# A longer ring of weight places and a split of one block of attention values in an eight-core decoder step

## The chip, the cores and the metric

The kernel runs on all 8 cores of one Trainium2 chip. Each core computes 64 of the 512 prompt positions and one of the 8 decode sequences, without talking to the others. The metric is device time in microseconds of the slowest core.

## The reference

Two decoder layers in float32. Each layer adds half a SwiGLU feed-forward, a mixer and half a second feed-forward; layer 0 mixes by latent attention, layer 1 by a short convolution.

```python
for i in range(DEPTH):
    xp = xp + 0.5 * swiglu(rmsnorm(xp, norm_ffn1[i]), w_ffn1_gate[i], w_ffn1_up[i], w_ffn1_down[i])
    ...
    if i % N_MIXERS == 0:
        mp, lat_p, kr_p = mla_prompt(hp, *mla_w)
        ms, lat_s, kr_s = mla_sample(hs, cache_latent, cache_krope, page_table, *mla_w)
    else:
        mp, conv_p = short_conv(hp, zero_buf, w_conv_in, conv_w, w_conv_out)
        ...
    xp = xp + mp
    xp = xp + 0.5 * swiglu(rmsnorm(xp, norm_ffn2[i]), w_ffn2_gate[i], w_ffn2_up[i], w_ffn2_down[i])
```

Sizes: width 1024, feed-forward 2816, 8 heads, latent 256, rotary key 64, 512 prompt positions, 2048 cached positions for each decode sequence.

## The kernel before

**Stages.** Stage A (to about 385 us) is the first feed-forward over all 512 positions; every core does it whole, because attention needs all of them. Stage B (to about 546 us) is attention for the core's own 66 prompt columns and its decode token (R = 67 rows). Stage C is everything after it for these 67 rows: the second feed-forward of layer 0 (`ffn_pe` 1), the first of layer 1 (`ffn_pe` 2), the convolution (`conv_pe`) and the last feed-forward (`ffn_pe` 3).

**The weight stream.** All big weights lie in HBM as one array `stream` of units of 128 x 2048 floats (1 MiB), in the order of use. SyncE (SP) loads unit after unit in `load_units` (L390), each into a place that `places()` (L161) assigns. Before a place is written again, SP waits until both halves ("pieces") of the unit in it were split (`wait_split`). A place's first use may wait for a reader of the memory beneath it (L410 to L420). SP is in order: a wait holds all later loads. Each piece is split by ScalarE (`split_hi`, L452, writes `w_hi`) and VectorE (`split_lo`, L459, writes `w_lo`), some 5 pieces (`LEAD`) ahead of TensorE, into 6 buffers; TensorE then does three products (hi x hi, lo x hi, hi x lo) for each piece, 24 matmuls of 512 columns for a unit.

**The places.** In stages B and C there are `SLOTS` = 4 places in `raw`, `raw_k` and `raw_s` (`FORE` = 2; they lie over memory of attention) and `MORE` = 6 places `raw_c`, over memory that attention uses. From unit 54 on (`C_UNIT`, the first of stage C) they form a ring of 12. The ring is this list:

```python
order = [SLOTS + MORE, first[0], SLOTS + MORE + 1, first[1]] + [SLOTS + x for x in range(MORE)] + first[2:]
```

`first` are the four places in `raw` that hold the output projection of attention (`wo`, units 50 to 53).

**End of attention.** `stage_B_pe` (L1216) runs through 21 key tiles; then come the prompt values (`values_pe`, L1099: 4 position tiles for each of 2 latent halves c and 2 head halves e, 8 matmul records of 264 columns each call), the softmax of the decode token (ScalarE `Exp` at L1459, announced by `pd_made`), the decode values (L1307, 17 tiles of 8 columns, and L1309), a turn of the result (L1312), the up-projection of values (L1319, reads `oL` and the 1 MiB `wuv` that GpSimd loads at L1653 on its own queue), and the output projection (`rows_product`, L1335, and `last_rows`, L1349). VectorE fills `oL` (L1600 for the prompt values, L1605 to L1608 for the decode values).

**The opening of a feed-forward** is the first matmul at L1747 in `opening_pe`; its last one is in `last_rows` (L1349). The three feed-forwards of stage C have the same 33 units and the same instructions, but that the last turns no rows for a next stage.

Of the kernel before, what the change touches and what calls it, by code (L numbers as in the profile page):

```python
# [31 lines left out]
P = 128  # L32
# [38 lines left out]
MORE = 6  # L71
# [89 lines left out]
def places():  # L161

    place, count, before = [], [0] * (SLOTS + MORE + FORE), [None] * (SLOTS + MORE + FORE)
    for u in range(len(UNITS)):
        if u == A_UNITS:
            before[A_SLOTS] = max(v for v in range(u) if is_mixed(UNITS[v]))
        if u < A_UNITS:
            i = u % A_SLOTS
        elif u < C_UNIT:
            i = (A_SLOTS, *((A_UNITS + x) % A_SLOTS for x in range(A_SLOTS)))[(u - A_UNITS) % SLOTS]  # L170
        else:
            first = [place[v][0] for v in range(C_UNIT - SLOTS, C_UNIT)]
            order = [SLOTS + MORE, first[0], SLOTS + MORE + 1, first[1]] + [SLOTS + x for x in range(MORE)] + first[2:]
            i = order[(u - C_UNIT) % len(order)]
        place.append((i, count[i], before[i]))
        count[i] += 1
        before[i] = u
    return place
# [17 lines left out]
def build(nc, a, out):  # L196
    ctx = ExitStack()
    AREA = 12384
    with ctx:
# [27 lines left out]
        with ExitStack() as z:  # L227
            x_own = sb("x_own", [P, KD, R], F32, z)
            st = sb("st", [P, 8, NT], F32, z)
            kv_row = sb("kv_row", [P, CL], F32, z)  # L230
            cq_row = sb("cq_row", [P, QR], F32, z)
            cosr = sb("cosr", [P, NT, RH], F32, z)
            sinr = sb("sinr", [P, NT, RH], F32, z)
            mask_r = sb("mask_r", [P, QT, NQ], F32R, z)
            acc_own = sb("acc_own", [P, P], F32, z)
            ends = KD * R + 8 * NT + CL + QR + 2 * NT * RH + QT * NQ + P
# [7 lines left out]
        cq = sb("cq", [P, QR])  # L244
        cqT_hi = sb("cqT_hi", [P, KQ, R], F32R)
        cqT_lo = sb("cqT_lo", [P, KQ, R], F32R)

        with ExitStack() as m:
            with ExitStack() as z:
                mix_t = sb("mix_t", [P, 3 * HALF], F32, z)  # L250
            g_hi = sb("g_hi", [P, max(CHUNKS), T], F32R, m)
            g_lo = sb("g_lo", [P, max(CHUNKS), T], F32R, m)
            xT = sb("xT", [P, KD, T], F32, m)
            mix_hi = sb("mix_hi", [P, 3, KH, HALF], F32R, m)
            mix_lo = sb("mix_lo", [P, 3, KH, HALF], F32R, m)
            h_hi = sb("h_hi", [P, KD, T], F32R, m)
            h_lo = sb("h_lo", [P, KD, T], F32R, m)
            acc = sb("acc", [P, T], F32, m)
# [7 lines left out]
            assert max(CHUNKS) * 2 * T + KD * T < AREA < max(CHUNKS) * 2 * T + KD * T + 6 * KH * HALF  # L266
        with ExitStack() as m:
            wuk_hi = sb("wuk_hi", [P, KC, KEYW], F32R, m)
            wuk_lo = sb("wuk_lo", [P, KC, KEYW], F32R, m)
            c_lat = sb("c_lat", [P, PAGES, CL], F32, m)  # L270
            kv_nat = sb("kv_nat", [P, NT, KVW], F32, m)
            lat = sb("lat", [P, NT, CL], F32, m)
            c_kr = sb("c_kr", [P, PAGES, ROPE], F32, m)
            ident_r = sb("ident_r", [P, P], F32R, m)
            sb("area_end", [P, AREA - 2 * KC * KEYW - PAGES * CL - NT * (KVW + CL) - PAGES * ROPE - P], F32, m)
# [9 lines left out]
            qT_n = sb("qT_n", [P, H, R], F32, m)  # L285
            qT_r = sb("qT_r", [ROPE, H, R], F32, m)
# [10 lines left out]
            latT_hi = sb("latT_hi", [P, NT, KC, P], F32R, m)  # L297
            latT_lo = sb("latT_lo", [P, NT, KC, P], F32R, m)
            krT = sb("krT", [ROPE, NT, P], F32, m)
            kr = sb("kr", [P, NT, ROPE], F32, m)  # L300
            ct_hi = sb("ct_hi", [P, 3, KC, P], F32R, m)
            ct_lo = sb("ct_lo", [P, 3, KC, P], F32R, m)
# [15 lines left out]
        with ExitStack() as m:  # L318
            raw_c = sb("raw_c", [P, MORE, UC], F32, m)
            sb("slots_end", [P, AREA - MORE * UC], F32, m)  # L320
# [8 lines left out]
            gc = sb("gc", [P, D], F32, m)  # L329
            gb = sb("gb", [P, D], F32, m)  # L330
# [896 lines left out]
        def stage_B_pe(pe):  # L1227
# [69 lines left out]
            values_pe(pe, 1, 0)  # L1297
# [4 lines left out]
            values_pe(pe, 1, 1).then_inc(pv_made, 1)  # L1302
# [6 lines left out]
            nc.tensor.matmul(ps[0:H, V_BANK, CL:CL + 1], dd[:, 2, :], ones[:, 0:1], start=True, stop=True).then_inc(pvd_made, 1)  # L1309
            pe.wait_ge(od_made, 1)  # L1310
# [48 lines left out]
        def stage_B_act(act):  # L1359
# [10 lines left out]
            nc.scalar.activation(q_sq[:, 0:QR], ps[:, CQ_BANK, :], ACT.Square, scale=own, accum_out=st[:, S_CQ, 0:1])  # L1370
# [101 lines left out]
        def stage_B_dve(dve, step):  # L1472
# [124 lines left out]
            for c in range(KC):  # L1597
                dve.wait_ge(pv_made, c + 1)
                for e in range(2):
                    ins = nc.vector.tensor_tensor(oL[:, c, e * HH:(e + 1) * HH, 0:NQ],  # L1600
                                                  ps[:, PV_BANK[2 * c + e], 0:HQ2].rearrange("p (h q) -> p h q", h=HH),
                                                  rden[:, e * HQ2:(e + 1) * HQ2].rearrange("p (h q) -> p h q", h=HH), ALU.mult)
                ins.then_inc(oL_made, 1)
# [4 lines left out]
            nc.vector.tensor_copy(oL[:, :, :, NQ], ps[:, V_BANK, 0:KC * H].rearrange("p (c h) -> p c h", c=KC)).then_inc(oL_made, 1)  # L1608
            for e in range(2):
# [341 lines left out]
        def conv_act(act):  # L1951
# [3 lines left out]
            act.wait_ge(rstd_made, n0 + 1)  # L1955

# [287 lines left out]
```

## Time and profile before

| what | value |
|---|---|
| runs | 887.88, 894.99, 890.14 us (median 890.14) |
| profiled execution, its own time | 887.54 us |
| span of its slowest core (core 5) | 886.0 us |
| spans of cores 0 to 7 | 881.2, 876.8, 881.8, 876.9, 881.6, 886.0, 882.5, 877.3 us |
| mean granted clock of cores 0 to 7 | 0.994, 1.000, 1.000, 1.000, 0.996, 0.994, 0.998, 1.000 |
| busy on core 5 | PE 96%, DVE 80%, ACT 59%, POOL 22% of the span |
| chain that ended last | PE 75%, DMA 9%, DVE 5%, ACT 5%, issue 4% |
| DMA | 176.07 MB, 199 GB/s over the span |

Times are from the start of a core's span. PE is TensorE, DVE VectorE, ACT ScalarE, POOL GpSimd, SP SyncE, which only issues transfers here. A line of kernel.py is L with its number. The granted clock is a share of 2.4 GHz: 0.50 is 1.2 GHz. The time of a run is its slowest core's; the profiled execution's time lies 1.5 us above its slowest span. PE is "busy" while matmuls overlap, so a busy PE can still be held up by short waits between them.

### The profile page before, as it was taken

How to read it: one execution, taken by the hardware profiler on the slowest of the kernel's cores; microseconds unless marked ns; L12 is line 12 of the kernel's file. 1: busy time of each engine (PE TensorE's matmuls, PEld its weight loads, DVE VectorE, ACT ScalarE, POOL GpSimd, SP SyncE). 2: the span in 40 equal slices, each digit the busy share in tenths (PEclk: the TensorE clock that was granted, in tenths of full speed). 3: DMA queues.
4: the chain of work that ended last, by engine and by line, in shares of the span. 5: the costliest groups of instructions: out<-in, count | busy, mean ns of one | idle time of the engine just before them, and what ended most of it. 6: DMA issues, size and time to landing. Idle time of an engine off the chain costs nothing.

```text
span 886.0 us, 16687 instructions; the slowest of 8 cores (876.8 to 886.0 us)
## 1 busy us (share of the span) xinstructions
PE 853.8 (96%) x5450; PEld 695.3 (78%) x5450; DVE 705.5 (80%) x816; ACT 526.8 (59%) x752; POOL 191.4 (22%) x183
## 2 busy tenths in 40 slices
PE   4999999999999999999999989999999999999996
PEld 3999999999999999996888865566756575556654
DVE  4889969959977775977565835998899998989785
ACT  4843543543553464566542516978797778788663
POOL 3554604613722450953000000000000000000000
PEclk9999999999999999999999998999999999999999
DMA  8322222223224214368112059999999999999993
GB/s 242 129 96 97 96 96 96 97 95 124 98 90 144 95 61 138 126 209 294 48 50 95 1 204 317 287 334 347 340 326 338 345 345 321 341 345 345 323 347 128
DMA packets 27887, 176.07 MB, mean 199 GB/s; under 512 B 4080, under 2 KB 4746, under 8 KB 8732
## 3 DMA queue, kind: packets, MB, share of 16 engines
q1 hardware_dynamic: 27084, 170.18, 57.2%
q0 software_dynamic: 720, 4.82, 1.5%
q8 instruction: 47, 0.77, 0.3%
q14 instruction: 36, 0.29, 0.1%
HBM read 174.63 MB, written 0.37 MB: 198 GB/s over the span
## 4 chain that ended last, share of the span: by engine, by line
PE 75%; DMA 9%; DVE 5%; ACT 5%; issue 4%; POOL 1%; SPq 0%; DVEq 0%; ACTq 0%; POOLq 0%
PE ps L494 16%; PE ps L1747 9%; PE ps L1335 7%; DMA raw_c<-in_stream 7%; PE ps L503 7%; PE ps L504 7%; PE ps L505 6%; PE ps L1053 5%; PE ps L1751 5%; PE ps L1349 3%; DVE w_lo L459 2%; ACT w_hi L452 2%; DMA raw<-in_stream 1%; PE ps L989 1%; PE ps L991 1%
## 5 line engine op out<-in xcount | busy, mean ns | idle before, releaser
L459 DVE TENSOR_TENSOR w_lo<-raw,w_hi 128x1024 fp32r<-128x1024 f32 (+2 forms) x220 | 262.8, 1212 | 49.7 <-ACT w_hi L452 47.8
L452 ACT CAST w_hi<-raw 128x1024 fp32r<-128x1024 f32 (+2 forms) x220 | 202.9, 934 | 114.3 <-PE ps L494 41.9
L459 DVE TENSOR_TENSOR w_lo<-raw_c,w_hi 128x1024 fp32r<-128x1024 f32 x114 | 133.7, 1217 | 8.9 <-ACT w_hi L452 8.3
L452 ACT CAST w_hi<-raw_c 128x1024 fp32r<-128x1024 f32 x114 | 116.3, 1049 | 25.1 <-PE ps L1751 8.6
L1747 PE MATMUL ps<-w_hi,hc_hi 128*67 128x512 f32 (+1 forms) x336 | 125.8, 379 | 2.4 <-DVE w_lo L459 2.3
L1747 PE MATMUL ps<-w_lo,hc_hi 128*67 128x512 f32 (+1 forms) x336 | 125.1, 377 | 0.0
L1751 PE MATMUL ps<-w_hi,hc_lo 128*67 128x512 f32 (+1 forms) x336 | 97.0, 378 | 0.0
L504 PE MATMUL ps<-h_lo,w_hi 128*128 128x258 f32 x304 | 86.0, 283 | 0.0
L505 PE MATMUL ps<-h_hi,w_lo 128*128 128x258 f32 x304 | 85.9, 283 | 0.0
L503 PE MATMUL ps<-h_hi,w_hi 128*128 128x258 f32 x304 | 85.8, 282 | 0.0
L1747 PEld LDWEIGHTS ps<-w_hi,hc_hi 128*67 128x67 f32 x336 | 46.2, 137 | 31.1 <-issue 6.8
L503 PE MATMUL ps<-mix_hi,w_hi 128*128 128x258 f32 x228 | 65.2, 286 | 1.9 <-DVE w_lo L459 0.8
L494 PE MATMUL ps<-g_lo,w_hi 128*128 128x258 f32 x332 | 66.8, 282 | 0.0
L494 PE MATMUL ps<-g_hi,w_lo 128*128 128x258 f32 x332 | 66.8, 282 | 0.0
L494 PE MATMUL ps<-g_hi,w_hi 128*128 128x258 f32 x332 | 66.8, 282 | 0.0
L1751 PEld LDWEIGHTS ps<-w_hi,hc_lo 128*67 128x67 f32 x336 | 45.4, 137 | 26.9
L1747 PEld LDWEIGHTS ps<-w_lo,hc_hi 128*67 128x67 f32 x336 | 46.3, 138 | 24.5
L504 PE MATMUL ps<-mix_lo,w_hi 128*128 128x258 f32 x228 | 64.4, 283 | 0.0
L505 PE MATMUL ps<-mix_hi,w_lo 128*128 128x258 f32 x228 | 64.2, 281 | 0.0
L645 POOL TENSOR_TENSOR raw<-raw 128x512 f32<-128x512 f32 x19 | 29.8, 1571 | 144.2 <-DMA raw<-in_stream 72.3
L505 PEld LDWEIGHTS ps<-h_hi,w_lo 128*128 128x128 f32 x304 | 57.5, 189 | 0.0
L503 PEld LDWEIGHTS ps<-h_hi,w_hi 128*128 128x128 f32 x304 | 57.4, 189 | 0.0
(372 smaller groups left out, 1830.4 us busy)
## 6 DMA issues: line engine op xcount, KB each, us to landing
raw<-in_stream SPq DMA_DIRECT2D x69, 1024.0 KB, 15.2
raw_c<-in_stream SPq DMA_DIRECT2D x57, 1024.0 KB, 22.2
raw_k<-in_stream SPq DMA_DIRECT2D x10, 1024.0 KB, 21.2
raw_s<-in_stream SPq DMA_DIRECT2D x10, 1024.0 KB, 21.6
raw<-in_stream SPq DMA_DIRECT2D x14, 512.0 KB, 3.7
raw<-in_stream SPq DMA_DIRECT2D x10, 640.0 KB, 3.9
xT<-in_xT SPq DMA_DIRECT2D x4, 516.0 KB, 9.5
wukT<-in_w_ukT POOLq DMA_DIRECT2D x1, 1024.0 KB, 11.0
```

The source lines that it names most:

```text
L452: nc.scalar.copy(kept(q)[0], raw_piece(q)).then_inc(hi_made, 1)
L459: nc.vector.tensor_tensor(lo, raw_piece(q), hi, ALU.subtract).then_inc(lo_made, 1)
L494: mm = nc.tensor.matmul(ps[:, b0 + b, 0:HALF], x, y[:, b * HALF:(b + 1) * HALF], start=s, stop=e)
L503: nc.tensor.matmul(o, wh, mh(k), start=fresh and k == 0, stop=False, skip_group_check=not fresh)
L504: nc.tensor.matmul(o, wh, ml(k), start=False, stop=False, skip_group_check=not fresh)
L505: mm = nc.tensor.matmul(o, wl, mh(k), start=False, stop=k == KH - 1, skip_group_check=not fresh)
L645: nc.gpsimd.tensor_tensor(half_of(0, 1), g1, u1, ALU.add)
L1053: mm = nc.tensor.matmul(ps[:, b + i, 0:w], x[:, c, :], m[:, c, i * w:(i + 1) * w], start=s, stop=last)
L1335: mm = nc.tensor.matmul(ps[0:R, b, :], x, w[:, q % NW, i * 512:(i + 1) * 512], start=first, stop=False)
L1349: mm = nc.tensor.matmul(ps[0:R, b, :], x, w[:, q % NW, i * 512:(i + 1) * 512], start=False, stop=end)
L1747: nc.tensor.matmul(ps[0:R, bank, 0:w], hc_hi[:, k, :], m, start=start, stop=False)
L1751: mm = nc.tensor.matmul(ps[0:R, bank, 0:w], hc_lo[:, k, :], piece(q, k - ks[0], w)[0], start=False, stop=k == KD - 1)
```

## The change

- `MORE` goes from 6 to 9: a ring of 15 places.
- The attention memory is laid out anew in the order of the last reader, so that the nine `raw_c` places come free one after another; each first use has its own wait.
- `raw_s` no longer lies over the mask of the scores, so it waits for the keys' rotary part and the latents (`kr_made`, `lat_made`) and not for the scores.
- The last call of `values_pe` (c = 1, e = 1) is cut in two: position tiles 0 and 1 before the decode values, tiles 2 and 3 after them. VectorE takes its multiply (`keep_values(1, 1)`) behind the decode values, and the up-projection waits for it from head 4 on.
- `gc` and `gb` of the convolution now lie over `silu_c` and `hid_c` of the feed-forwards; ScalarE waits in three places that these are read. A square whose elements nobody reads is written over `lat` and not over `q_sq`.

```diff
-MORE = 6
+MORE = 9
...
-            order = [SLOTS + MORE, first[0], SLOTS + MORE + 1, first[1]] + [SLOTS + x for x in range(MORE)] + first[2:]
+            order = [SLOTS + MORE, SLOTS + MORE + 1, SLOTS] + first[:3] + [SLOTS + x for x in range(1, MORE)] + first[3:]
...
                 elif i == SLOTS + MORE:
                     sp.wait_ge(qa_prod, 1)
                 elif i == SLOTS + MORE + 1:
+                    sp.wait_ge(kr_made, 1)
+                    sp.wait_ge(lat_made, NT)
+                elif i == SLOTS + 1:
                     sp.wait_ge(sc_prod, 2 * QT)
-                elif i == SLOTS:
+                elif i == SLOTS + 3:
                     sp.wait_ge(k_made, NKT)
-                elif i == SLOTS + 2:
+                elif i == SLOTS + 6:
                     sp.wait_ge(pvd_made, 1)
-                elif i == SLOTS + 4:
-                    sp.wait_ge(pv_made, KC)
                     sp.wait_ge(rows_out, 32)
+                elif i == SLOTS + 8:
+                    sp.wait_ge(pv_made, 3)
...
-        def values_pe(pe, c, e):
+        def values_pe(pe, c, e, tiles=range(QT)):
...
-            for i in range(QT):
+            for i in tiles:
...
-            values_pe(pe, 1, 0)
+            values_pe(pe, 1, 0).then_inc(pv_made, 1)
...
-            values_pe(pe, 1, 1).then_inc(pv_made, 1)
+            values_pe(pe, 1, 1, range(QT // 2))
...
             nc.tensor.matmul(ps[0:H, V_BANK, CL:CL + 1], dd[:, 2, :], ones[:, 0:1], start=True, stop=True).then_inc(pvd_made, 1)
+            values_pe(pe, 1, 1, range(QT // 2, QT)).then_inc(pv_made, 1)
             pe.wait_ge(od_made, 1)
...
-            pe.wait_ge(oL_made, 3)
             for h in range(H):
+                if h % HH == 0:
+                    pe.wait_ge(oL_made, 3 + h // HH)
...
-            nc.scalar.activation(q_sq[:, 0:QR], ps[:, CQ_BANK, :], ACT.Square, scale=own, accum_out=st[:, S_CQ, 0:1])
+            nc.scalar.activation(lat[:, 0:2, :].rearrange("p t c -> p (t c)"), ps[:, CQ_BANK, :], ACT.Square, scale=own,
+                                 accum_out=st[:, S_CQ, 0:1])
...
+            dve.wait_ge(pv_made, 1)
+            keep_values(0, 0)
+            keep_values(0, 1).then_inc(oL_made, 1)
+            dve.wait_ge(pv_made, 2)
+            keep_values(1, 0).then_inc(oL_made, 1)
             dve.wait_ge(pvd_made, 1)
...
             nc.vector.tensor_copy(oL[:, :, :, NQ], ps[:, V_BANK, 0:KC * H].rearrange("p (c h) -> p c h", c=KC)).then_inc(oL_made, 1)
+            dve.wait_ge(pv_made, 3)
+            keep_values(1, 1).then_inc(oL_made, 1)
...
                 if j == 5:
+                    if i == 3:
+                        act.wait_ge(u_made, 2)
...
             norm_act(act, "conv")
             act.wait_ge(rstd_made, n0 + 1)
+            act.wait_ge(hid_c_made, 2 * NBLK)
+            act.wait_ge(hid_turned, 2 * NBLK)
```

The rest of the diff moves allocations in `build` and takes out the fillers that held the areas equal.

On SP, this is what stands behind the loads of `wo` before: the first loads of stage C, one turn of the ring of 12 (`raw` here are the places of `wo`; a name in brackets is the semaphore waited for, `lo_made` that of the split).

```order
L422 DMA raw_k<-in_stream 128x2048 [waits qa_prod]
L422 DMA raw<-in_stream 128x2048 [waits lo_made]
L422 DMA raw_s<-in_stream 128x2048 [waits sc_prod]
L422 DMA raw<-in_stream 128x2048 [waits lo_made]
L422 DMA raw_c<-in_stream 128x2048 [waits k_made]
L422 DMA raw_c<-in_stream 128x2048
L422 DMA raw_c<-in_stream 128x2048 [waits pvd_made]
L422 DMA raw_c<-in_stream 128x2048
L422 DMA raw_c<-in_stream 128x2048 [waits pv_made,rows_out]
L422 DMA raw_c<-in_stream 128x2048
L422 DMA raw<-in_stream 128x2048 [waits lo_made] x2
```

The same place on SP after the change, one turn of the ring of 15:

```order
L420 DMA raw_k<-in_stream 128x2048 [waits qa_prod]
L420 DMA raw_s<-in_stream 128x2048 [waits kr_made,lat_made]
L420 DMA raw_c<-in_stream 128x2048
L420 DMA raw<-in_stream 128x2048 [waits lo_made] x3
L420 DMA raw_c<-in_stream 128x2048 [waits sc_prod]
L420 DMA raw_c<-in_stream 128x2048
L420 DMA raw_c<-in_stream 128x2048 [waits k_made]
L420 DMA raw_c<-in_stream 128x2048 x2
L420 DMA raw_c<-in_stream 128x2048 [waits pvd_made,rows_out]
L420 DMA raw_c<-in_stream 128x2048
L420 DMA raw_c<-in_stream 128x2048 [waits pv_made]
L420 DMA raw<-in_stream 128x2048 [waits lo_made]
```

Eight loads stand ahead of the wait for the last key (`k_made`), where four stood; eleven ahead of the wait for the decode values (`pvd_made`), where six stood.

On PE, the end of attention before, from the softmax of the decode token to the up-projection (`sc`, `lat`: prompt values; `scd`: decode values; `mx`: their turn):

```order
L1301 MATMUL ps<-dd,ones 128x8 [waits dgd_made]
L1105 MATMUL ps<-sc,lat 128x264 [waits p_made]
L1105 MATMUL ps<-sc,lat 128x264 x3
L1307 MATMUL ps<-lat,scd 8x256 [waits pd_made]
L1307 MATMUL ps<-c_lat,scd 8x256 x16
L1309 MATMUL ps<-ones,dd 8x1 [waits psumd_made]
L1312 MATMUL ps<-ident,mx 128x8 [waits od_made]
L1312 MATMUL ps<-ident,mx 128x8
L1319 MATMUL ps<-oL,wuv 128x67 [waits wuv_in,oL_made]
L1319 MATMUL ps<-oL,wuv 128x67 x15
```

And after the change (its lines are 2 lower or the same):

```order
L1299 MATMUL ps<-dd,ones 128x8 [waits dgd_made]
L1103 MATMUL ps<-sc,lat 128x264 [waits p_made]
L1103 MATMUL ps<-sc,lat 128x264
L1305 MATMUL ps<-lat,scd 8x256 [waits pd_made]
L1305 MATMUL ps<-c_lat,scd 8x256 x16
L1307 MATMUL ps<-ones,dd 8x1 [waits psumd_made]
L1103 MATMUL ps<-sc,lat 128x264 [waits p_made]
L1103 MATMUL ps<-sc,lat 128x264
L1311 MATMUL ps<-ident,mx 128x8 [waits od_made]
L1311 MATMUL ps<-ident,mx 128x8
L1319 MATMUL ps<-oL,wuv 128x67 [waits wuv_in,oL_made]
L1319 MATMUL ps<-oL,wuv 128x67 x7
```

Two of the four matmuls moved from ahead of the decode values to behind them, in front of the turn that waits for VectorE (`od_made`).

## Rows read from the trace of the kernel before

**Rows 1.** Busy time by stretch, core 5: length, PE, PEld, DVE, ACT, POOL, PEclk, DMA share, GB/s.

```profile
460.00:480.00 20.00, 20.00 (x120) 17.07 (x119) 10.68 (x20) 5.57 (x11) 0.00 (x0) 1.00 0.00 1
...
520.00:540.00 20.00, 18.57 (x81) 12.56 (x80) 3.74 (x7) 3.44 (x5) 0.00 (x0) 0.74 0.61 197
...
580.00:600.00 20.00, 20.00 (x94) 12.10 (x93) 17.79 (x17) 16.05 (x19) 0.00 (x0) 1.00 1.00 336
```

**Rows 2.** Timeline of SP, core 5, first loads of stage C: start, us, what.

```profile
425.63 0.33 SPq L422 DMA_DIRECT2D raw_k<-in_stream  x1
...
508.52 19.68 SPq L422 DMA_DIRECT2D raw_c<-in_stream  x6
528.37 12.44 SPq L422 DMA_DIRECT2D raw<-in_stream  x2
```

**Rows 3.** Timeline of PE, core 5: opening and last matmul of two feed-forwards.

```profile
640.75 0.41 PE L1747 MATMUL ps<-w_hi,hc_hi 128*67 128x512 f32 x1
...
734.59 0.40 PE L1349 MATMUL ps<-w_hi,hidT_lo 128*67 128x512 f32 x1
...
783.37 0.41 PE L1747 MATMUL ps<-w_hi,hc_hi 128*67 128x512 f32 x1
...
882.24 0.39 PE L1349 MATMUL ps<-w_hi,hidT_lo 128*67 128x512 f32 x1
```

**Rows 4.** Waits of ACT and of PE, core 5, 783 to 883 us: total, times, longest.

```profile
ACT w_hi L452 <- DMA raw<-in_stream: 8.7, 8, 1.9
...
PE ps L1335 <- DVE hidT_lo L1842: 3.0, 1, 3.0
```

**Rows 5.** Timeline of ACT, core 5: splits of the last pieces of two feed-forwards.

```profile
724.00 2.01 ACT L452 CAST w_hi<-raw_c 128x1024 fp32r<-128x1024 f32 x2
...
872.24 2.00 ACT L452 CAST w_hi<-raw_c 128x1024 fp32r<-128x1024 f32 x2
```

**Rows 6.** Timeline of PE, core 5, end of attention; in brackets the idle time before.

```profile
515.42 2.05 PE L1105 MATMUL ps<-sc,lat 128*128 128x264 f32 x8
517.40 0.60 PE L1307 MATMUL ps<-lat,scd 128*8 128x256 f32 x2
524.74 0.19 PE L1309 MATMUL ps<-ones,dd 128*8 128x1 f32 x2
525.92 0.26 PE L1312 MATMUL ps<-ident,mx 8*128 8x8 f32 x2 [0.99 <-DVE mx L1606]
526.61 6.40 PE L1319 MATMUL ps<-oL,wuv 128*128 128x67 f32 x32 [0.44 <-DVE oL L1608]
...
540.66 0.42 PE L1349 MATMUL ps<-w_hi,oT_hi 128*67 128x512 f32 x1
```

**Rows 7.** Timelines of ACT, DVE and POOL there, core 5, and the landing of wuv.

```profile
515.99 0.32 ACT L1459 ACTIVATE scd<-scd 128x136 f32<-128x136 f32 x1 [2.27 <-DVE scd L1592]
...
516.72 1.63 DVE L1600 TENSOR_TENSOR oL<-ps,rope_t 128x264 f32<-128x264 f32 x4
...
511.63 0.55 POOL L1653 DMA_DIRECT2D wuv<-in_w_uv  x1 [100.02 <-DVE kss L1070]
...
DMA to landing us min/median/max: 9.3/9.3/9.3
```

**Rows 8.** Timeline of PE on core 2, whose span is 881.8 us, at the same four places.

```profile
527.47 3.76 PE L1319 MATMUL ps<-oL,wuv 128*128 128x67 f32 x32 [0.44 <-DVE oL L1608]
...
536.74 0.42 PE L1349 MATMUL ps<-w_hi,oT_hi 128*67 128x512 f32 x1
...
779.62 0.42 PE L1747 MATMUL ps<-w_hi,hc_hi 128*67 128x512 f32 x1
...
878.31 0.40 PE L1349 MATMUL ps<-w_hi,hidT_lo 128*67 128x512 f32 x1
```

**Rows 9.** Busy time from 526 to 538 us on core 0, then on core 4; columns as in rows 1.

```profile
526.00:538.00 12.00, 11.22 (x53) 8.41 (x54) 2.50 (x6) 2.85 (x4) 0.00 (x0) 0.72 0.82 262
...
526.00:538.00 12.00, 11.99 (x49) 8.15 (x49) 4.58 (x6) 4.97 (x6) 0.00 (x0) 0.72 1.01 354
```

More of the change, by code:

```diff
@@ L197, in build @@
     ctx = ExitStack()
-    AREA = 12384
     with ctx:
@@ L233, in build @@
             sinr = sb("sinr", [P, NT, RH], F32, z)
-            mask_r = sb("mask_r", [P, QT, NQ], F32R, z)
             acc_own = sb("acc_own", [P, P], F32, z)
-            ends = KD * R + 8 * NT + CL + QR + 2 * NT * RH + QT * NQ + P
+            cqT_hi = sb("cqT_hi", [P, KQ, R], F32R, z)
+            ends = KD * R + 8 * NT + CL + QR + 2 * NT * RH + P + KQ * R
         raw_s = sb("raw_s", [P, ends])
@@ L243, in build @@
         raw_k = sb("raw_k", [P, UC])
-        cq = sb("cq", [P, QR])
-        cqT_hi = sb("cqT_hi", [P, KQ, R], F32R)
-        cqT_lo = sb("cqT_lo", [P, KQ, R], F32R)
+        mask_r = sb("mask_r", [P, QT, NQ], F32R)
         with ExitStack() as m:
@@ L252, in build @@
             g_lo = sb("g_lo", [P, max(CHUNKS), T], F32R, m)
-            xT = sb("xT", [P, KD, T], F32, m)
             mix_hi = sb("mix_hi", [P, 3, KH, HALF], F32R, m)
             mix_lo = sb("mix_lo", [P, 3, KH, HALF], F32R, m)
-            h_hi = sb("h_hi", [P, KD, T], F32R, m)
-            h_lo = sb("h_lo", [P, KD, T], F32R, m)
-            acc = sb("acc", [P, T], F32, m)
+            xT = sb("xT", [P, KD, T], F32, m)
             inv = sb("inv", [P, T], F32, m)
@@ L265, in build @@
             cmask = sb("cmask", [P, QT, NQ], F32, m)
-            assert max(CHUNKS) * 2 * T + KD * T < AREA < max(CHUNKS) * 2 * T + KD * T + 6 * KH * HALF
+            acc = sb("acc", [P, T], F32, m)
+            h_hi = sb("h_hi", [P, KD, T], F32R, m)
+            h_lo = sb("h_lo", [P, KD, T], F32R, m)
         with ExitStack() as m:
+            cq = sb("cq", [P, QR], F32, m)
+            cqT_lo = sb("cqT_lo", [P, KQ, R], F32R, m)
+            kv_nat = sb("kv_nat", [P, NT, KVW], F32, m)
+            qT_n = sb("qT_n", [P, H, R], F32, m)
+            latT_hi = sb("latT_hi", [P, NT, KC, P], F32R, m)
+            latT_lo = sb("latT_lo", [P, NT, KC, P], F32R, m)
+            qT_r = sb("qT_r", [ROPE, H, R], F32, m)
+            krT = sb("krT", [ROPE, NT, P], F32, m)
             wuk_hi = sb("wuk_hi", [P, KC, KEYW], F32R, m)
             wuk_lo = sb("wuk_lo", [P, KC, KEYW], F32R, m)
+            c_kr = sb("c_kr", [P, PAGES, ROPE], F32, m)
+            ct_hi = sb("ct_hi", [P, 3, KC, P], F32R, m)
+            ct_lo = sb("ct_lo", [P, 3, KC, P], F32R, m)
             c_lat = sb("c_lat", [P, PAGES, CL], F32, m)
-            kv_nat = sb("kv_nat", [P, NT, KVW], F32, m)
             lat = sb("lat", [P, NT, CL], F32, m)
-            c_kr = sb("c_kr", [P, PAGES, ROPE], F32, m)
+            kr = sb("kr", [P, NT, ROPE], F32, m)
             ident_r = sb("ident_r", [P, P], F32R, m)
-            sb("area_end", [P, AREA - 2 * KC * KEYW - PAGES * CL - NT * (KVW + CL) - PAGES * ROPE - P], F32, m)
             with ExitStack() as r:
@@ L284, in build @@
             rope_t = sb("rope_t", [P, 4, HQ // 2], F32, m)
-            qT_n = sb("qT_n", [P, H, R], F32, m)
-            qT_r = sb("qT_r", [ROPE, H, R], F32, m)
             with ExitStack() as r:
@@ L296, in build @@
             m.enter_context(nc.sbuf_tensor("qa_space", [P, 2 * KC * H * (R + 1)], F32))
[L297 to L302, printed above, removed]
             ckT = sb("ckT", [ROPE, 3, P], F32, m)
@@ L319, in build @@
             raw_c = sb("raw_c", [P, MORE, UC], F32, m)
-            sb("slots_end", [P, AREA - MORE * UC], F32, m)
             hf = sb("hf", [P, KD, R], F32, m)
@@ L328, in build @@
             sqc = sb("sqc", [P, D], F32, m)
-            gc = sb("gc", [P, D], F32, m)
-            gb = sb("gb", [P, D], F32, m)
+            gc, gb = (t[:].rearrange("p b n -> p (b n)") for t in (silu_c, hid_c))
             u_row = sb("u_row", [P, D], F32, m)
@@ L1596, in stage_B_dve, with keep_values @@
             dve.wait_ge(rden_made, 2)
[L1597 to L1603, printed above, removed]
+            def keep_values(c, e):
+                return nc.vector.tensor_tensor(oL[:, c, e * HH:(e + 1) * HH, 0:NQ],
+                                               ps[:, PV_BANK[2 * c + e], 0:HQ2].rearrange("p (h q) -> p h q", h=HH),
+                                               rden[:, e * HQ2:(e + 1) * HQ2].rearrange("p (h q) -> p h q", h=HH), ALU.mult)
+            dve.wait_ge(pv_made, 1)
[3 more added lines that the diff above has]
+            keep_values(1, 0).then_inc(oL_made, 1)
             dve.wait_ge(pvd_made, 1)
```

## The prediction

> **What bounds the kernel now.** I read the busy time by stretch first, to see which resource is full where. Through attention TensorE is busy without a break while the DMA engines stand still; from the second feed-forward on the DMA engines are full as well, at 336 GB/s in the stretch shown [rows 1]. So there is a stretch with idle transfer time ahead of one in which transfers may set the pace.
>
> The timeline of SP shows why the idle time isn't used. The first load of stage C leaves at 425.6 us, and the first of `raw_c` only at 508.5, when the last key is done; the six `raw_c` loads take until 528.2 to be issued [rows 2]. Before attention ends, the ring can take 12 units, no more.
>
> Next I compared two feed-forwards with the same 33 units on TensorE. The second of stage C runs from its opening at 640.75 to 734.59 + 0.40, which is 94.24 us. The last one runs from 783.37 to 882.24 + 0.39, which is 99.26 us [rows 3]. It does no more work, so it loses 5.0 us. The waits say to what: in that last feed-forward ScalarE's splits wait for transfers (8.7 us on `raw` alone), and TensorE stands 3.0 us in one piece near the end behind what follows from them [rows 4]. The stream falls behind slowly: a unit is 1.049 MB, at 336 GB/s 3.12 us, while TensorE takes 94.24 / 33 = 2.86 us for one. The units loaded ahead are eaten up at about a quarter of a microsecond a unit, and near the end of the kernel none are left. The last one's first split starts when its load lands: its last piece is split at 873.2 us, 89.9 after the opening, where the same piece of the earlier feed-forward is split 84.3 after its opening (the second of the two casts in each row, one microsecond in) [rows 5].
>
> **Three more units ahead.** The ring of 15 keeps its order, so from about 543 us on each load waits for a split that is 15 units back and not 12: every unit leaves when the unit three before it left, and with full engines it lands when that one landed. The three extra megabytes move in the idle stretch (the loads ahead of `k_made` now leave between 426 and 480 us). What is the same: the SP waits in the new order come in the order of their releases, so none holds back a later load more than now. The last unit then lands 3 x 3.12 = 9.4 us earlier, its last piece can be split at 863.8. Without waiting TensorE would want it 84.3 after the opening, at 867.6, or at 866.7 with the 0.95 us below taken off. That leaves 2.9 us, so the transfers no longer set the end, and what is late next is TensorE itself, at the 94.24 us of rows 3. Gain: **-5.0 us**. From both sides: if the lead were lost again it is 0; more than 5.0 can't come from loads, because that is all the last feed-forward loses against the undisturbed one.
>
> **The split of the values.** Before, the 8 records of the last call take 515.42 to 517.40, 1.98 us; then come the decode values, from 517.40 to 524.93; then TensorE stands 0.99 for VectorE, turns the result, and stands 0.44 again before the up-projection at 526.61 [rows 6]. After the change half of that call, 0.99 us, stands in the first gap. Two conditions. The decode values must be able to start 0.99 us earlier, at 516.41: `pd_made` comes at 515.99 + 0.32 = 516.31 [rows 7], which just fits (0.1 us; without that cover the gain falls by what it is late). And the gap must be long enough: 0.99 for 0.99. So the turn comes at about 524.97 and not 525.92. Gain: **-0.95 us**; bounds 0 and -1.0. VectorE's multiply for the moved quarter, 1.63 / 4 = 0.41 us [rows 7], now stands behind the decode copy; TensorE needs it from head 4, after half of the 3.8 us that the up-projection takes at full clock, so nothing waits. On VectorE only the later `oT_lo` is queued behind it, which waits for the up-projection anyway.
>
> **The clock behind the gaps.** On core 5, which sets the time, the granted clock is 0.74 over 520 to 540 [rows 1]: it falls to 0.50, which is 1.2 GHz, just after those two gaps. From the start of the up-projection to the first matmul of the last output rows core 5 takes 540.66 - 526.61 = 14.05 us, core 2 at full clock 536.74 - 527.47 = 9.27 [rows 6, 8]. The fall costs 4.8 us. It is there on cores 0 and 4 too (0.72 in both [rows 9]), and not on the other five. With the change 0.95 of the 1.43 us of standing still is filled with matmuls, and the row shows the fall right behind this gap, so I take it to go away on the core that decides. Bounds: 0 and -4.8 on core 5. This is the term I trust least.
> The Trainium skill ("TensorE: Matmul & The Clock Gate", Part 1: The HAM clock gate) says that the clock is granted by a monitor that runs on its own beat and doesn't start anew with the kernel, so which core is caught is partly chance. That three of eight cores fall here agrees. By that rule alone a fall may stay, as in the first rival.
>
> **Edits at nothing.** The square into `lat` has the same size. ScalarE's new waits are for reads of the stage before, whose last matmuls are over. Three more loads land beside the key tiles; loads already do so now, and TensorE is at 20.00 of 20 there [rows 1]; I take 0, at worst some tenths.
>
> **The sum.** Core 5: 886.0 - 5.0 - 0.95 - 4.8 = 875.25. But then core 2 is later. Its last feed-forward takes 878.31 + 0.40 - 779.62 = 99.09 [rows 8], 4.85 too much, and it has no fall to lose: 881.8 - 4.85 - 0.95 = 876.0. With the 1.5 us around the span that is 877.5 for the profiled execution, 10.0 less than its 887.54. The median of the runs is 890.14, so I forecast **880.1 us**, 1.1% faster. A measurement of this kernel can tell about 1% from no change, so the bound is 881.2.
>
> **Rivals.**
> *The fall of the clock stays on a late core.* For it: the second gap of 0.44 stays, and a core with no fall (core 2) shows it as core 5 does [rows 6, 8], so standing still isn't the whole cause. Against: the larger gap goes. Core 5 then ends at 886.0 - 5.0 - 0.95 = 880.05, and the time is 5.95 less than now: 884.2.
> *The lead is lost again.* The margin is 2.9 us over some 320 us of full engines; a stream 1% slower eats it, one 3% slower eats all 9.4. For it: all cores load at once, and some stretches may be slower than the 336 GB/s shown. Against: the same bytes move in the same stretch. Then only 0.95 stays, and perhaps not the clock: 889.2.
> *`wuv` comes late.* Its load leaves at 511.63 on GpSimd's queue and lands 9.3 later at 520.9 [rows 7], beside two units of the stream; now three units leave at 508.5 with it, and three more when the decode values are done. If the stream's loads go first, `wuv` lands behind seven units: if the three of now took 508.5 to 520.9, that is 12.4 + 4 x 3.12 = 24.9 us, 533.4. The up-projection wants it at 525.7; from there on it decides. TensorE would stand 7.7 us and the clock would fall on every core: core 2 at 881.8 - 4.85 - 0.95 + 7.7 + 4.8 = 888.5, some 2.5 over the profiled time: 892.6, slower than now. Against: behind the three units that leave ahead of it, `wuv` lands one unit later than now, at 524.0, in time; only the three that leave some 12 us after it could make it late.
> The Trainium skill ("DMA: Bandwidth & Descriptors", Queues, rings and completion order) says that a DMA engine takes turns between the queues it has work for. By that rule `wuv` would land as early as now, whatever stands in SP's queue, and this rival would fall away. No row separates the two queues' turns.
>
> **Chances.** Forecast (both) 0.48; clock stays 0.32; lead lost 0.13; `wuv` late 0.03; else 0.04. Faster by over 1%: 0.48 and half of the rest, 0.50. Slower by over 1% needs more than the third rival gives: 0.03. Within 1%: 0.47. The forecast's own range is 876 to 882.5 (the excess of the median over the profiled time is 2.6, and may go). With the clock's rival and part of the lost lead I give 874 to 888.
>
> **What would show it.** In the profile after: `raw_c` loads issued at about 426 and 478, and eleven loads of stage C out by 510; ScalarE in the last feed-forward waiting for TensorE and not for transfers, and 94 us from its opening to its last matmul; no idle time of 0.99 ahead of the turn; granted clock 1.00 from 520 to 540 on the slowest core. Wrong if the last feed-forward still takes 97 or more, if the up-projection starts at the same distance from the last key, or if a late core still shows 0.5 there.

## The result

| what | before | after |
|---|---|---|
| median of 5 runs each | 890.14 us (887.88 to 899.81) | 877.92 us (877.64 to 879.15) |
| ratio, with its 95% interval | | 0.9866 [0.9836, 0.9896] |
| profiled execution | 887.54 us | 877.86 us |
| span of its slowest core | 886.0 us (core 5) | 876.3 us (core 7) |

The change makes the kernel 1.3% faster; forecast were 880.1 us and 1.1%. In some experiments below cores were clocked down for long stretches: where these were cores 4 to 7 alone, the spans of cores 0 to 3 are compared, and where it was all cores, their times decide nothing and the profile is used up to the end of attention only.

### The profile page after: what moved, and what is told of

The parts are those of the page before. It is cut to its first block, busy times and chain, and to the rows that moved or that the text cites. A ratio compares the mean times of both kernels' runs of the same rounds, so it can differ in the third digit from the quotient of the medians.

```text
span 876.3 us, 16689 instructions; the slowest of 8 cores (872.5 to 876.3 us)
## 1 busy us (share of the span) xinstructions
PE 850.2 (97%) x5450; PEld 694.2 (79%) x5450; DVE 706.5 (81%) x816; ACT 529.1 (60%) x752; POOL 191.2 (22%) x183
## 4 chain that ended last, share of the span: by engine, by line
PE 85%; DVE 5%; issue 4%; ACT 3%; DMA 1%; POOL 1%; SPq 0%; DVEq 0%; ACTq 0%; POOLq 0%
PE ps L492 16%; PE ps L1754 14%; PE ps L1335 10%; PE ps L1758 7%; PE ps L501 7%; PE ps L503 6%; PE ps L502 6%; PE ps L1051 6%; PE ps L1349 3%; DVE w_lo L457 2%; DMA raw<-in_stream 1%; ACT w_hi L450 1%; PE ps L987 1%; PE ps L989 1%; PE ps L988 1%
## 5 line engine op out<-in xcount | busy, mean ns | idle before, releaser
L457 DVE TENSOR_TENSOR w_lo<-raw,w_hi 128x1024 fp32r<-128x1024 f32 (+2 forms) x206 | 245.8, 1209 | 41.2 <-ACT w_hi L450 39.2
L450 ACT CAST w_hi<-raw 128x1024 fp32r<-128x1024 f32 (+2 forms) x206 | 188.8, 927 | 99.8 <-PE ps L492 42.4
L457 DVE TENSOR_TENSOR w_lo<-raw_c,w_hi 128x1024 fp32r<-128x1024 f32 x136 | 159.6, 1217 | 6.6 <-ACT w_hi L450 4.5
L450 ACT CAST w_hi<-raw_c 128x1024 fp32r<-128x1024 f32 x136 | 139.2, 1050 | 26.3 <-PE ps L1758 11.7
L502 PEld LDWEIGHTS ps<-h_lo,w_hi 128*128 128x128 f32 x304 | 57.5, 189 | 0.0
## 6 DMA issues: line engine op xcount, KB each, us to landing
wukT<-in_w_ukT POOLq DMA_DIRECT2D x1, 1024.0 KB, 10.1
```

What stands on the lines that cost most here:

```text
L450: nc.scalar.copy(kept(q)[0], raw_piece(q)).then_inc(hi_made, 1)
L457: nc.vector.tensor_tensor(lo, raw_piece(q), hi, ALU.subtract).then_inc(lo_made, 1)
L502: nc.tensor.matmul(o, wh, ml(k), start=False, stop=False, skip_group_check=not fresh)
```

## The profile after

Spans and clocks of three of the cores, profile after:

```profile
core 2: 873.7 us, clock 1.000
...
core 5: 875.6 us, clock 0.999
...
core 7: 876.3 us, clock 0.997
```

The slowest core is another one. What lowers the clock of core 7 lies at 28 to 32 us, far from the change (busy time of core 7; the columns are those of rows 1):

```profile
28.00:32.00 4.00, 3.98 (x21) 3.98 (x21) 3.32 (x3) 4.00 (x7) 3.53 (x5) 0.57 0.25 72
```

4.00 us at a clock of 0.57 are worth 1.7 us at full clock.

Timeline of SP on core 7, the first loads of stage C [rows 2]:

```profile
427.68 0.33 SPq L420 DMA_DIRECT2D raw_k<-in_stream  x1
428.16 0.33 SPq L420 DMA_DIRECT2D raw_s<-in_stream  x1
428.54 0.42 SPq L420 DMA_DIRECT2D raw_c<-in_stream  x1
444.99 20.68 SPq L420 DMA_DIRECT2D raw<-in_stream  x3
479.71 47.90 SPq L420 DMA_DIRECT2D raw_c<-in_stream  x8
536.71 0.33 SPq L420 DMA_DIRECT2D raw<-in_stream  x1
```

Six loads leave by 466 us and the next eight from 479.7 on, where before `raw_c` began at 508.5. In narrower stretches, the last six of these eight:

```profile
510.36 1.27 SPq L420 DMA_DIRECT2D raw_c<-in_stream  x3
...
526.33 1.27 SPq L420 DMA_DIRECT2D raw_c<-in_stream  x3
```

So eight loads leave ahead of the last key, in the stretch in which the engines stood still, three more with it, and three when the decode values are done.

Busy time by stretch, core 7 [rows 1 and 9]:

```profile
460.00:480.00 20.00, 20.00 (x121) 17.33 (x122) 10.91 (x19) 6.72 (x13) 0.00 (x0) 1.00 0.15 54
520.00:540.00 20.00, 19.56 (x106) 12.03 (x104) 6.99 (x11) 4.97 (x6) 0.00 (x0) 1.00 0.87 275
580.00:600.00 20.00, 20.00 (x91) 11.96 (x90) 17.99 (x17) 15.69 (x18) 0.00 (x0) 1.00 1.00 342
526.00:538.00 12.00, 11.56 (x67) 8.21 (x67) 5.67 (x9) 4.92 (x6) 0.00 (x0) 1.00 0.80 254
```

TensorE keeps its 20.00 of 20 at 460 to 480 us although loads now run beside the keys, so that edit costs nothing there. The granted clock at 520 to 540 us is 1.00 where it was 0.74 (2.4 GHz throughout, no stretch at 1.2).

The last feed-forward on core 7, opening and last matmul [rows 3 and 8], and what ScalarE waited for in it [rows 4]:

```profile
779.37 0.42 PE L1754 MATMUL ps<-w_hi,hc_hi 128*67 128x512 f32 x1
...
872.57 0.40 PE L1349 MATMUL ps<-w_hi,hidT_lo 128*67 128x512 f32 x1
```

```profile
ACT w_hi L450 <- PE ps L1758: 6.3, 19, 0.3
ACT w_hi L450 <- PE ps L1335: 5.3, 16, 0.3
```

That is 872.57 + 0.40 - 779.37 = 93.60 us; all eight cores take 93.56 to 93.67. ScalarE's splits wait in pieces of 0.3 us for TensorE to free a buffer, and none waits for a transfer. The chain that ended last says the same: 85% PE and 1% DMA, where it was 75% and 9%.

The end of attention on core 7 [rows 6], TensorE's timeline:

```profile
510.19 5.61 PE L1103 MATMUL ps<-sc,lat 128*128 128x264 f32 x24
...
517.25 1.16 PE L1103 MATMUL ps<-sc,lat 128*128 128x264 f32 x4
518.34 0.60 PE L1305 MATMUL ps<-lat,scd 128*8 128x256 f32 x2
...
525.68 0.19 PE L1307 MATMUL ps<-ones,dd 128*8 128x1 f32 x2
525.80 1.16 PE L1103 MATMUL ps<-sc,lat 128*128 128x264 f32 x4
526.89 0.28 PE L1311 MATMUL ps<-ident,mx 8*128 8x8 f32 x2
527.61 3.76 PE L1319 MATMUL ps<-oL,wuv 128*128 128x67 f32 x32 [0.44 <-DVE oL L1613]
...
536.88 0.42 PE L1349 MATMUL ps<-w_hi,oT_hi 128*67 128x512 f32 x1
```

The moved half stands ahead of the turn (L1311), and the 0.99 us of standing still are gone. From the first prompt value to the up-projection it takes 17.41 to 17.42 us on every core, before 18.24 to 18.26: -0.82 to -0.85. The up-projection takes 3.76 us on all eight.

ScalarE, VectorE and GpSimd there [rows 7], and the landing of `wuv`:

```profile
517.82 0.32 ACT L1460 ACTIVATE scd<-scd 128x136 f32<-128x136 f32 x1 [2.27 <-DVE scd L1593]
...
527.38 0.43 DVE L1600 TENSOR_TENSOR oL<-ps,rope_t 128x264 f32<-128x264 f32 x1
...
513.46 0.55 POOL L1660 DMA_DIRECT2D wuv<-in_w_uv  x1 [99.80 <-DVE kss L1068]
...
DMA to landing us min/median/max: 12.3/12.3/12.3
```

`wuv` lands at 525.8, 1.8 us ahead of its reader.

## The experiments

**One and two places fewer.** The change, with the ring at 13 and at 14 places in place of 15:

```diff
-MORE = 9
+MORE = 7      # ring13
+MORE = 8      # ring14
```

> After, with the ring of 13 places (seven in raw_c). My theory (each place loaded ahead is worth one unit of 3.1 us in the last feed-forward, until the 5 us it loses are paid): the last feed-forward takes 95 to 97 us on the late cores, 0.5 to 3 us more than TensorE needs; time 879 to 881.5, ratio 0.988 to 0.991. Rival (an effect of the layout, not of the places): like after, 878, ratio 0.987.

> After, with the ring of 14 places (eight in raw_c). My theory: the second place pays nearly all of the rest; last feed-forward 93.6 to 94.5 us; time 877.8 to 878.6, ratio 0.986 to 0.987, and so the ninth place of raw_c is worth under 0.5 us. Rival (the lead is eaten up faster than I worked out): last feed-forward 95 or more, 879.5 or more.

Measured: ring of 13, 883.38 us, ratio 0.9943 [0.9925, 0.996]; ring of 14, 878.42 us, ratio 0.9882 [0.9866, 0.9899]; before on this chip 888.43. Ring of 13, core 6: the last feed-forward with the wait near its end, ScalarE's wait, and the busy time behind TensorE's stop:

```profile
779.10 0.42 PE L1754 MATMUL ps<-w_hi,hc_hi 128*67 128x512 f32 x1
...
868.95 0.92 PE L1335 MATMUL ps<-w_hi,hidT_hi 128*67 128x512 f32 x2 [3.92 <-DVE hidT_lo L1849]
...
878.72 0.40 PE L1349 MATMUL ps<-w_hi,hidT_lo 128*67 128x512 f32 x1
```

```profile
ACT w_hi L450 <- DMA raw_c<-in_stream: 9.7, 9, 1.4
```

```profile
869.00:873.00 4.00, 4.00 (x13) 2.30 (x14) 3.90 (x5) 1.88 (x3) 0.00 (x0) 0.57 0.00 0
```

The feed-forward takes 100.02 us (96.1 to 100.5 over the cores), 6.4 more than TensorE needs. My theory gave at most 3 and a time of 879 to 881.5, so it missed by 2 us. The last row shows what I had left out: TensorE stands 3.92 us, and right behind it the clock falls to 1.2 GHz. That is another 1.7 us at full clock. It happens on five of the eight cores, and there a wait for transfers is paid for twice. It needn't be: in the profile of before TensorE stands 1.3 to 3.3 us at this place on all eight cores, and the clock falls on core 6 alone.

Ring of 14, cores 6 and 0, opening and last matmul, and ScalarE's wait on core 6:

```profile
777.47 0.41 PE L1754 MATMUL ps<-w_hi,hc_hi 128*67 128x512 f32 x1
...
874.57 0.40 PE L1349 MATMUL ps<-w_hi,hidT_lo 128*67 128x512 f32 x1
```

```profile
776.54 0.41 PE L1754 MATMUL ps<-w_hi,hc_hi 128*67 128x512 f32 x1
...
869.74 0.40 PE L1349 MATMUL ps<-w_hi,hidT_lo 128*67 128x512 f32 x1
```

```profile
ACT w_hi L450 <- DMA raw_c<-in_stream: 7.9, 6, 1.7
```

Core 0 is done in 93.60 us; core 6 needs 97.50, core 7 95.9 and core 4 94.9. The time is as expected (the ratio lies 0.001 above the range), but the last feed-forward of these cores isn't: 14 places are just at the edge, and the ninth place in `raw_c` is what covers them.

**No place more.** The change with the ring of 12 (`MORE = 6`): new memory order and split stay.

> After, with the ring of 12 places (six in raw_c in place of nine; new memory order and split stay). My theory, after 13 places took 883.4 and 14 took 878.4 (the stream sets the end until there is lead enough): no fall of the clock at the end of attention on any core, the up-projection as early as in after, and yet hardly a gain, since the last feed-forward waits for the transfers by one unit of 3.1 us more than with 13: 98 to 103 us on all cores, time 885 to 887.5, ratio 0.996 to 0.999. Rival (the attention's gains of 0.95 and 4.8 us come through by themselves): 880 to 883, ratio 0.990 to 0.994. Rival (the new memory order, by which loads leave earlier, does the work): like after, 878, ratio 0.988.

Measured, cores 0 to 3: the slowest of them takes 884.45 us in the median of 6 runs (883.4 to 886.3), before 887.5 (885.5 to 888.4): 3.05 less. With the 1.5 us around the span that is 886, as my theory said, and not the 880 to 883 of the rival by which the attention's gains come through alone, nor the 878 of the one by which the new memory order does the work. Core 3, last feed-forward; SP's loads; busy time at the end of attention:

```profile
779.73 0.41 PE L1754 MATMUL ps<-w_hi,hc_hi 128*67 128x512 f32 x1
...
880.55 0.40 PE L1349 MATMUL ps<-w_hi,hidT_lo 128*67 128x512 f32 x1
```

```profile
480.18 31.94 SPq L420 DMA_DIRECT2D raw_c<-in_stream  x5
537.21 0.33 SPq L420 DMA_DIRECT2D raw<-in_stream  x1
```

```profile
526.00:538.00 12.00, 11.56 (x69) 8.26 (x68) 5.22 (x9) 4.45 (x6) 0.00 (x0) 1.00 0.06 21
```

The clock holds at the end of attention on all of them. But at 512.1 every free place is taken, SP issues nothing until 537.2, and from 526 to 538 the DMA engines move 21 GB/s while TensorE goes ahead; so the last feed-forward takes 101.2 us here (101.2 to 103.3 on the four). What the attention saves is waited for again. Leaving early is worth little without places to leave for: the loads up to 512.1 are those of the ring of 15, and what its three more places add are the three loads at 526.3, in the stretch that is empty here.

**The split undone.** The change, but with the last call of the values whole, as before:

```diff
-            values_pe(pe, 1, 1, range(QT // 2))
+            values_pe(pe, 1, 1).then_inc(pv_made, 1)
...
-            values_pe(pe, 1, 1, range(QT // 2, QT)).then_inc(pv_made, 1)
```

> After, but the last quarter of the prompt values stands whole ahead of the decode values again (ring of 15 and new memory order stay). My theory (the gap calls the fall of the clock; the lead keeps the last feed-forward at TensorE's pace): idle time of about 0.99 us ahead of the turn; the granted clock falls to 0.50 within 3 us of the up-projection's start on about half of the cores (3 to 6 of 8); the last feed-forward takes 93.6 to 94.5 us; time 881.5 to 884, ratio to before 0.991 to 0.995. Rival (the falls are there but cost nothing at the end): 878 to 880, ratio 0.987 to 0.990. Rival (no fall on any core: loads or layout ended it): 878.5 to 879.5.

Measured, cores 0 to 3: the slowest takes 879.5 us in the median of 6 runs (876.6 to 881.2), before 887.5. That is 881.0 with the 1.5 us around it, half a microsecond under the range I gave; the ratio of the two spans, 0.991, lies in it. Cores 0 and 1 at the same three places, TensorE:

```profile
526.93 0.26 PE L1310 MATMUL ps<-ident,mx 8*128 8x8 f32 x2 [0.99 <-DVE mx L1610]
527.62 6.36 PE L1318 MATMUL ps<-oL,wuv 128*128 128x67 f32 x32 [0.44 <-DVE oL L1612]
541.67 0.42 PE L1348 MATMUL ps<-w_hi,oT_hi 128*67 128x512 f32 x1
```

```profile
525.47 0.26 PE L1310 MATMUL ps<-ident,mx 8*128 8x8 f32 x2 [0.99 <-DVE mx L1610]
526.17 3.76 PE L1318 MATMUL ps<-oL,wuv 128*128 128x67 f32 x32 [0.44 <-DVE oL L1612]
535.44 0.42 PE L1348 MATMUL ps<-w_hi,oT_hi 128*67 128x512 f32 x1
```

Busy time of core 0 behind them:

```profile
526.00:538.00 12.00, 10.63 (x44) 8.68 (x45) 2.26 (x7) 1.81 (x3) 0.00 (x0) 0.60 0.76 252
```

The gap is back on all eight cores, and behind it the clock falls on three of them (0, 5 and 7). From the up-projection to the last rows core 0 takes 541.67 - 527.62 = 14.05 us, core 1 takes 9.27, so the fall costs 4.78. Nothing after it waits: core 0 ends at 880.7, cores 1 to 3 at 875.0, 874.9 and 876.9, and the last feed-forward takes 93.6 us on all four.

**The split alone**, in the kernel before (ring of 12, old memory order); VectorE's block moves as in the change:

```diff
-            values_pe(pe, 1, 1).then_inc(pv_made, 1)
+            values_pe(pe, 1, 1, range(QT // 2))
...
+            values_pe(pe, 1, 1, range(QT // 2, QT)).then_inc(pv_made, 1)
```

> Before, with the split of the values alone (ring of 12, old memory order). My theory: no idle time of 0.99 us ahead of the turn, and no fall of the clock there on any core; wuv still lands about 9.3 us after its issue; but the stream of weights comes no earlier, so what the attention saves is waited for again in the last feed-forward, which then takes 97 to 102 us on the cores that come early; time 884 to 887, ratio 0.995 to 0.998. Rival (the fall is chance, or due to the 0.44 us gap as well): falls on some cores, 887 to 889, ratio 0.998 to 1.000. Rival (the split gives most of the gain by itself): 878 to 880, ratio 0.987 to 0.990.

Its time, 913.2 us where before took 915.4, decides nothing. The end of attention does; core 0, TensorE and busy time:

```profile
525.66 1.16 PE L1105 MATMUL ps<-sc,lat 128*128 128x264 f32 x4
526.75 0.28 PE L1313 MATMUL ps<-ident,mx 8*128 8x8 f32 x2
527.47 3.76 PE L1321 MATMUL ps<-oL,wuv 128*128 128x67 f32 x32 [0.44 <-DVE oL L1613]
```

```profile
527.00:538.00 11.00, 10.56 (x63) 7.62 (x63) 5.09 (x8) 4.96 (x6) 0.00 (x0) 1.00 1.00 339
```

`wuv` lands after 7.5 to 10.2 us, as in the kernel before. Over all profiles, the kernels with the gap (before, and four of the change with the split undone) show a fall to 0.50 within 3 us of the up-projection's start on 20 of 40 cores; the kernels with the gap filled, whatever their ring and memory order (nine profiles), on none of 72. From 430 us until there the clock is full in all of them, but for cores 4 to 7 of two profiles (0.98 to 0.99). From the up-projection to the last rows the 20 cores take 12.4 us (16 of them) or 14.0 (four) in place of 9.3, so a fall costs 3.2 or 4.8. The loads and the memory order are in both groups. So the split is what ends the fall, and on which core it falls without the split is chance. The split does two things at once, though: it fills 0.99 us of standing still, and it puts matmuls of 264 columns behind 7 us of matmuls of 8 columns. No run separates the two; that it is the standing still is my reading.

**Loads into `raw_c` held back** until the decode values are done, with all 15 places; the other waits of their first use go, but for that of the last place:

```diff
-                elif i == SLOTS + 1:
-                    sp.wait_ge(sc_prod, 2 * QT)
-                elif i == SLOTS + 3:
-                    sp.wait_ge(k_made, NKT)
-                elif i == SLOTS + 6:
+                elif i == SLOTS:
                     sp.wait_ge(pvd_made, 1)
```

> After, ring of 15, but every load into raw_c waits until the decode values are done, so that none of the nine leaves in the idle stretch. My theory (places are worth something only because the idle stretch fills them): the stream's end comes later than before, the last feed-forward takes 99 us or more with splits that wait for transfers, 887 to 893, ratio 0.997 to 1.004. wuv, with no other load of weights in flight, lands in 3 to 6 us instead of 12.3. Rival (the number of places by itself, as slack against unevenness): 878 to 880, ratio 0.987 to 0.989.

The time, 915.5 us where before took 917.8, decides nothing, so what holding back costs stays open. As SP is in order, the three loads into `raw` behind the first one are held back too. The run served for `wuv`: with no other load of weights under way it lands 5.1 to 6.5 us after its issue on the eight cores.

**Earlier runs of the same kernels.** Before the runs above, the split undone was run three times, the split alone twice, and the ring of 12 once, with the same code. What was expected of them:

The split undone:

> After, but the last quarter of the prompt values stands whole ahead of the decode values again (ring of 15, new memory order). My theory (the filled gap holds the clock, the lead keeps the last feed-forward at TensorE's pace): the idle time of about 0.99 us ahead of the turn is back; the granted clock falls to about 0.5 for 7 to 10 us behind the end of attention on some cores, the last feed-forward takes 93.6 to 94.0 us from its opening to its last matmul on all; time 882 to 884, a ratio to before of 0.991 to 0.994. Rival (the loads or the new layout ended the fall, or it was chance that it was absent): no fall on any core, 0.95 us lost only, 878.5 to 879, ratio 0.987 to 0.988.

> After, but the last quarter of the prompt values stands whole ahead of the decode values again (ring of 15 and new memory order stay). My theory (the filled gap holds the clock; the lead keeps the last feed-forward at TensorE's pace): the idle time of about 0.99 us ahead of the turn is back; the granted clock falls to 0.5 for 7 to 10 us behind the end of attention on some of the cores; the last feed-forward takes 93.6 to 94.5 us from its opening to its last matmul on all; time 882 to 884, ratio to before 0.992 to 0.995. Rival (the loads or the new layout ended the fall, or its absence was chance): no fall on any core, 0.95 us lost and no more, 878.5 to 879.5, ratio 0.987 to 0.989.

> After, but the last quarter of the prompt values stands whole ahead of the decode values again (ring of 15 and new memory order stay). My theory (the filled gap holds the clock; the lead keeps the last feed-forward at TensorE's pace): the idle time of about 0.99 us ahead of the turn is back; the granted clock falls to 0.5 for 7 to 10 us behind the end of attention on some of the cores; the last feed-forward takes 93.6 to 94.5 us from its opening to its last matmul on all; time 882 to 884, ratio to before 0.992 to 0.995. Rival (the loads or the new layout ended the fall, or its absence was chance): no fall on any core, 0.95 us lost and no more, 878.5 to 879.5, ratio 0.987 to 0.989.

The split alone:

> Before, with the split of the values alone (ring of 12, old memory order). My theory: no idle time of 0.99 us ahead of the turn and no fall of the clock there on any core; the last feed-forward still waits for transfers and takes 96 to 100 us; the 0.95 us and, on the cores that fell, 4.8 us leave the attention's end; as the stream doesn't go faster, part of that is given back in the last feed-forward of the late cores; time 882 to 887, ratio 0.991 to 0.997. wuv still lands about 9.3 us after its issue. Rival (the fall is chance, or is due to the 0.44 us gap as well): falls on some cores, 887 to 889, ratio 0.997 to 1.000. Rival (the split does all of the gain): 878 to 879, ratio 0.987.

> Before, with the split of the values alone (ring of 12, old memory order). My theory: no idle time of 0.99 us ahead of the turn, and no fall of the clock there on any core; wuv still lands about 9.3 us after its issue; but the stream of weights comes no earlier, so what the attention saves is waited for again in the last feed-forward, which then takes 97 to 102 us on the cores that come early; time 884 to 887, ratio 0.995 to 0.998. Rival (the fall is chance, or due to the 0.44 us gap as well): falls on some cores, 887 to 889, ratio 0.998 to 1.000. Rival (the split gives most of the gain by itself): 878 to 880, ratio 0.987 to 0.990.

The ring of 12:

> After, with the ring of 12 places (six in raw_c in place of nine; new memory order and split stay). My theory (the gain is in the units loaded ahead in the idle stretch): no fall of the clock at the end of attention; the last feed-forward takes 96 to 99.5 us on the late cores, because ScalarE's splits wait for transfers; 882 to 885, ratio 0.991 to 0.995. Rival (only that loads leave earlier through the new memory order counts, not the number of places): the last feed-forward 93.6 to 94 us, time like after, 878, ratio 0.987.

The times are 916.2, 932.0 and 913.4 us for the split undone, 914.2 and 933.8 for the split alone and 911.8 for the ring of 12, where before took 917.8, 935.1 and 915.4 on the three chips (917.8 for the ring of 12 as well); they decide nothing. What was expected of the clock at the end of attention can be read: with the split undone it falls to 0.50 on 5, 4 and 5 of the eight cores, with the split alone and with the ring of 12 on none.

## Why the prediction was right, and where not

The profiled execution was forecast at 877.5 and took 877.86; the time at 880.1 and took 877.92. The working was not as good as that, and that the first two lie so close is luck: core 2, which the sum puts last at 876.0, takes 873.7, and the time is set by core 7 at 876.3, which lost 1.7 us to a lower clock at 28 to 32 us, a term that the sum doesn't have.

**The lead.** The mechanism is shown: ScalarE no longer waits for transfers, and places taken away bring the wait back. The three added units don't move ahead of the last key, as the prediction has it, but at 526 us. On core 5 the last unit of the stream lands at 860.0 us, before at 873.0: 13.0 earlier for the 9.4 worked out (9.3 in the mean of the eight cores). The size in the profile: core 5 from 99.26 to 93.6 us, -5.6 for the -5.0 forecast, because the last feed-forward needs 93.6 and not the 94.24 of the one I compared it with. The step that failed is the bound, "more than 5.0 can't come from loads". With the ring of 12 and the attention's gains, the last feed-forward loses 7.6 to 9.7 us: if TensorE comes earlier and the stream doesn't, the wait grows. The margin of 2.9 us was worked out against the 0.95 alone, too, and for the last piece but one: the last is split at 874.1 us, 90.8 after the opening, in the earlier feed-forward 85.6 after it, which makes 3.3. With the clock's 4.8 taken off as well it is 1.5 short, but the stream came 3.6 us earlier there than worked out, and the lead held. What 14 places do (3.9 us late on core 6) shows that 15 are hardly more than enough; with 15 the last unit lands 2.9 to 5.6 us before its last piece is split.

**The split.** -0.82 to -0.85 for -0.95 forecast. A half of the call takes 1.09 us (517.25 to 518.34), not half of 1.98; VectorE's quarter of 0.43 us behind the copy delays nobody, as forecast.

**The clock.** The term I trusted least held: 9.25 us from the up-projection to the last rows on core 5 (14.05 before), the forecast's -4.8. That the split ends the fall was argued then and is shown now. Core 5 after, TensorE:

```profile
526.76 3.76 PE L1319 MATMUL ps<-oL,wuv 128*128 128x67 f32 x32 [0.44 <-DVE oL L1613]
...
536.01 0.42 PE L1349 MATMUL ps<-w_hi,oT_hi 128*67 128x512 f32 x1
```

**The edits at nothing.** From the first matmul with the keys' weights (`wuk_hi`) to the prompt values TensorE takes 97.6 us in the mean of the cores after and 97.9 before, so the loads beside the keys cost nothing. But that first matmul comes at 411.0 us after and at 409.9 before (411.1 with 13 places, 411.4 with 14). The sum has "some tenths" at worst for it. Whether the new memory order does it or chance isn't shown.

**What the sum left out.** There is a second fall, late in the last feed-forward, behind TensorE's stop. One minus the granted clock, times the span, is the time that a core loses to the lower clock. In the mean of cores 0 to 3 over all runs it is 4.75 us before, 2.13 without the gap but with the ring of 12, and 2.09 with the ring of 15 but the gap back, these three on one chip, and 0.1 in the runs of after: either part takes away a little over half. The profiles say where: the ring of 12 has the late fall on all four of these cores, the split undone on none. (A third, short one at 20 to 32 us, worth 1.7 us, comes on single cores in several profiles, before and after alike; two of the four cores with the ring of 12 have it, so not all of the 2.13 is the late one.) In the profile of before only one core showed the late fall, so I had not seen it. The parts don't stand as I shared them out: I gave 5.0 to the lead and 5.75 to split and clock. One at a time, each with the new memory order, they are worth 8.0 and 3.05 us in the slowest of four cores (887.5 to 879.5 and to 884.45). Their sum, 11.05, is near the 12.2 of the medians; it is the shares that the sum had wrong, and the late fall is one likely reason.

**The median.** I carried the 2.6 us by which the runs of before lie above their profile over to the kernel after. They went: the runs of after lie within 1.5 us, of before within 12. Fewer falls that come by chance are the likely reason; it was not tried by itself.

**`wuv`.** It lands 12.3 us after its issue on core 7, where core 5 took 9.3 before (10.7 to 12.3 over all cores, 7.3 to 10.1 before): about one unit later, as estimated, and in time. The Trainium skill ("DMA: Bandwidth & Descriptors", Queues, rings and completion order) says that an engine takes turns between its queues. By my reading of that rule the landing would not have moved when one more load stood in SP's queue; here the measurement decides: about 5.5 us alone, 8.7 before, 11.6 after (means of the eight cores). The trace agrees with the turns and not with my reading: on all eight cores `wuv` lands within 1.2 us of the third of the loads that left some 2 us ahead of it (on core 7 at 525.8, that load at 527.0), so it neither waits behind that load nor is sheltered from it.

The rivals: "the clock fall stays" and "the lead is lost again" both name a real cause, as the experiments that bring each back show, but neither came in the change itself. "`wuv` comes late" didn't come either: it lands 1.2 us or less from the third load and not behind the seventh.

## What to carry to other kernels

A stream that is loaded ahead and an engine that is sped up belong together: sped up without more places, the engine waits for the stream at the end (3 us gained), and only with places to fill in an idle stretch does the gain stay (12 us in the runs of the change). Price a gap in TensorE's work with the clock that may fall behind it: here 1.43 us of standing still cost 3.2 or 4.8 more on half of the cores, and a stop of 3.9 us 1.7 more. When two terms of a sum meet in one wait, work out what each is worth alone as well: here it was 8.0 and 3.05 us, and not the 5.0 and 5.75 of the forecast.

## What the runs showed of the hardware

Which core the clock falls on behind a gap is chance, but whether it falls at all depends on the kernel: it fell on 20 of 40 cores with a gap of 0.99 and one of 0.44 us, on none of 72 with the 0.44 alone. A single profile shows only some of the falls that the runs pay for: that of before has the late one on one core of eight. The Trainium skill ("TensorE: Matmul & The Clock Gate", HAM oscillation — how this bites in real kernels) says that waits for transfers between bursts of matmuls send the engine back to the lower clock, so that the next burst starts slow. The ring of 13 agrees: 3.92 us of waiting, then 0.57 over the next 4 us.
